# Column groups for the samples' values and the layer 1 queries, and a wait for the cached keys alone

## The diff under test

The cached values get a semaphore of their own and are issued after the small attention tables; the samples' scores wait for the keys alone. The samples' values of head group g go to PSUM rows 32 g to 32 g + 31 of one bank, and the three groups take turns, step by step. One VectorE operation scales all three, so the transposes are 2 in place of 6. The two halves of a query block of layer 1 go to PSUM rows 0 to 63 and 64 to 127 of a bank, taking turns; the bank alternates by head, and ScalarE moves both halves at once. A head's query rows then take 2 transposes in place of 4.

```diff
@@ -219,7 +219,7 @@
             places_at, ("cKT", [P, 2, 2, CKEYS]), ("cV", [P, 2, 7, HPG * HD]), ("S2", [P, 2, NG, T0]),
             ("pT", [P, 2, 2, NG * P]), ("Qd", [P, AC, NSR]), ("oT", [P, AC, 2, T1]), ("sbias", [NSR, SCOLS]),
             ("psT", [P, KBLOCKS, NSR]), ("pN", [P, NG, NSR]), ("dist", [P, NG, T0]), ("sel", [OWN0 + T1, 2 * T1]),
-            ("sO", [NSR, AW]))
+            ("sO", [NG * NSR, HPG * HD]))
         assert end <= places_at + 4 * S * BLK
         xr_at = cursor["at"]
         xr = place("xr", [P, 2, D])
@@ -299,7 +299,7 @@
         gains_loaded, x_loaded = sem("gains_loaded"), [sem(f"x_loaded{k}") for k in range(4)]
         mix_loaded, consts_loaded, rows_loaded = sem("mix_loaded"), sem("consts_loaded"), sem("rows_loaded")
         ident_loaded, x_rows_loaded = sem("ident_loaded"), sem("x_rows_loaded")
-        att_loaded, cache_loaded, gain_swapped = sem("att_loaded"), sem("cache_loaded"), sem("gain_swapped")
+        att_loaded, keys_cached, values_cached, gain_swapped = (sem(n) for n in ("att_loaded", "keys_cached", "values_cached", "gain_swapped"))
         landed = [sem(f"landed{r}") for r in range(PLACES)]
         v_half, q1_half = sem("v_half"), sem("q1_half")
         ones_set = sem("ones_set")
@@ -376,10 +376,10 @@
                 if name == "w_o":
 
                     sp.wait_ge(values_done, U1 * TOP)
-                    sp.dma_start(cKT[:], i["cacheKT"]).then_inc(cache_loaded, 16)
-                    sp.dma_start(cV[:], i["cacheV"]).then_inc(cache_loaded, 16)
+                    sp.dma_start(cKT[:], i["cacheKT"]).then_inc(keys_cached, 16)
                     for t, s in ((sbias, "sbias"), (dist, "dist"), (sel, "sel")):
                         sp.dma_start(t[:], i[s]).then_inc(att_loaded, 16)
+                    sp.dma_start(cV[:], i["cacheV"]).then_inc(values_cached, 16)
                 for b in range(blocks):
                     if room(n):
 
@@ -778,7 +778,7 @@
 
 
             pe.wait_ge(queries_placed, 1)
-            pe.wait_ge(cache_loaded, 16 * 2)
+            pe.wait_ge(keys_cached, 16)
 
             pe.wait_ge(hk_made, 4)
             for c in range(2):
@@ -855,22 +855,26 @@
             turn_prompts(0)
 
             pe.wait_ge(sT_moved, 1)
+            pe.wait_ge(values_cached, 16)
+            cached = [[(12 + b, b, 0) for b in range(2)], [(4 * b + n, b, 1 + n) for b in range(2) for n in range(4)],
+                      [(8 + 2 * b + n, b, 5 + n) for b in range(2) for n in range(2)]]
             for g in range(NG):
-                out = ps[0:NSR, 4 + g // 2, g % 2 * HPG * HD:(g % 2 + 1) * HPG * HD]
-
-                cached = [[(12 + b, b, 0) for b in range(2)], [(4 * b + n, b, 1 + n) for b in range(2) for n in range(4)],
-                          [(8 + 2 * b + n, b, 5 + n) for b in range(2) for n in range(2)]][g]
-                pe.matmul(out, pN[NEW0:NEW0 + NEW, g, :], vrow[NEW0:NEW0 + NEW, 0, g * HPG * HD:(g + 1) * HPG * HD], start=True, stop=False)
-                for n, b, blk in cached:
-                    last = pe.matmul(out, psT[:, n, :], cV[:, b, blk, :], start=False, stop=((n, b, blk) == cached[-1]))
+                pe.matmul(ps[g * NSR:(g + 1) * NSR, 4, 0:HPG * HD], pN[NEW0:NEW0 + NEW, g, :], vrow[NEW0:NEW0 + NEW, 0, g * HPG * HD:(g + 1) * HPG * HD],
+                          start=True, stop=False)
+            for step in range(len(cached[1])):
+                for g in range(NG):
+                    if step < len(cached[g]):
+                        n, b, blk = cached[g][step]
+                        last = pe.matmul(ps[g * NSR:(g + 1) * NSR, 4, 0:HPG * HD], psT[:, n, :], cV[:, b, blk, :], start=False,
+                                         stop=(step == len(cached[g]) - 1))
             last.then_inc(so_full, 1)
             turn_prompts(1)
             prompt_values(0)
             prompt_values(1)
 
-            pe.wait_ge(so_moved, 2)
-            for n in range(AC):
-                last = pe.transpose(ps[:, 7, n * NSR:(n + 1) * NSR], sO[:, n * P:(n + 1) * P], ident[0:NSR, 0:NSR])
+            pe.wait_ge(so_moved, 1)
+            for n in range(2):
+                last = pe.transpose(ps[:, 7, n * NG * NSR:(n + 1) * NG * NSR], sO[:, n * P:(n + 1) * P], ident[0:NG * NSR, 0:NG * NSR])
             last.then_inc(sO_turned, 1)
 
 
@@ -900,26 +904,23 @@
             def query1(h):
 
                 pe.wait_ge(hT1_made, 1)
-                for half in range(2):
-
-                    if h:
-                        pe.wait_ge(q1row_moved, 2 * h)
-                    r = arrived("peer_q1", 2 * h + half)
-                    weights = places(r).rearrange("p (j c f) -> p c j f", j=2, c=DC)
-                    for c in range(DC):
-                        last = pe.matmul(ps[0:T1, 4 + half, 0:256], hT1[:, c, :], weights[:, c],
+                if h >= 2:
+                    pe.wait_ge(q1row_moved, h - 1)
+                weights = [places(arrived("peer_q1", 2 * h + half)).rearrange("p (j c f) -> p c j f", j=2, c=DC) for half in range(2)]
+                for c in range(DC):
+                    for half in range(2):
+                        last = pe.matmul(ps[half * HALF:(half + 1) * HALF, 4 + h % 2, 0:256], hT1[:, c, :], weights[half][:, c],
                                          start=(c == 0), stop=(c == DC - 1))
-                    last.then_inc(q1_full if half else q1_half, 1)
+                        if c == DC - 1:
+                            last.then_inc(q1_full if half else q1_half, 1)
 
             def turn_query1(h):
 
-                pe.wait_ge(q1row_moved, 2 * h + 2)
+                pe.wait_ge(q1row_moved, h + 1)
                 if h >= 2:
                     pe.wait_ge(q1_moved, h - 1)
-                for half in range(2):
-                    for p in range(2):
-                        to, at = (p * 2 + half) * T1, (half * 2 + p) * P
-                        last = pe.transpose(ps[:, h % 2, to:to + T1], hrow[0:T1, h % 2, at:at + P], ident[0:T1, 0:T1])
+                for p in range(2):
+                    last = pe.transpose(ps[:, h % 2, p * P:(p + 1) * P], hrow[:, h % 2, p * P:(p + 1) * P], ident[:])
                 last.then_inc(q1T_full, 1)
 
             for h in range(2):
@@ -1157,10 +1158,6 @@
             act.activation(pN[NEW0:NEW0 + NEW], ps[NEW0:NEW0 + NEW, 7, 0:NG * NSR].rearrange("p (g r) -> p g r", g=NG), ACT.Copy).then_inc(sT_moved, 1)
             move_values(1, 2, 3)
             move_probabilities(0)
-
-            act.wait_ge(so_full, 1)
-            act.wait_ge(sm_out, 1)
-            act.activation(sO[:, 512:AW], ps[0:NSR, 5, 0:AW - 512], ACT.Copy, scale=stat[0:NSR, 27:28]).then_inc(so_moved, 1)
             move_probabilities(1)
             own = slice(0, 2 * T1)
             act.wait_ge(x2_full, AC // 2)
@@ -1169,11 +1166,10 @@
             root(7, stat[own, 36:37], stat[own, 35:36])
 
             def move_query1_rows(h):
-                for half in range(2):
-                    act.wait_ge(q1_full if half else q1_half, h + 1)
-                    act.wait_ge(root_known, 2)
-                    act.activation(hrow[0:T1, h % 2, half * 256:half * 256 + 256],
-                                   ps[0:T1, 4 + half, 0:256], ACT.Copy, scale=stat[0:T1, 37:38]).then_inc(q1row_moved, 1)
+                act.wait_ge(q1_half, h + 1)
+                act.wait_ge(q1_full, h + 1)
+                act.wait_ge(root_known, 2)
+                act.activation(hrow[:, h % 2, 0:256], ps[:, 4 + h % 2, 0:256], ACT.Copy, scale=stat[:, 37:38]).then_inc(q1row_moved, 1)
 
             def move_query1(h):
                 act.wait_ge(q1T_full, h + 1)
@@ -1540,10 +1536,11 @@
                 chain(dve.reciprocal(total, total))
                 dve.tensor_scalar(S2[:, pr], S2[:, pr], total, None, ALU.mult).then_inc(pp_out, 1)
             dve.wait_ge(sm_exp, 1)
-            dve.reciprocal(stat[0:NSR, 27:28], stat[0:NSR, 27:28]).then_inc(sm_out, 1)
+            for g in range(NG):
+                dve.reciprocal(stat[g * NSR:(g + 1) * NSR, 24:25], stat[0:NSR, 27:28]).then_inc(sm_out, 1)
             dve.wait_ge(so_full, 1)
-            dve.wait_ge(sm_out, 1)
-            dve.tensor_scalar(sO[:, 0:512], ps[0:NSR, 4, :], stat[0:NSR, 27:28], None, ALU.mult).then_inc(so_moved, 1)
+            dve.wait_ge(sm_out, NG)
+            dve.tensor_scalar(sO[:], ps[0:NG * NSR, 4, 0:HPG * HD], stat[0:NG * NSR, 24:25], None, ALU.mult).then_inc(so_moved, 1)
 
 
             for nth in range(2):
@@ -1561,7 +1558,7 @@
                 rows = slice(j * HD, (j + 1) * HD)
                 for c in range(2):
                     h = 2 * c + j
-                    src = ps[rows, 7, 0:AC * NSR].rearrange("p (g c r) -> p g c r", g=NG, c=2)[:, :, c, h * NW:(h + 1) * NW]
+                    src = ps[rows, 7, 0:AC * NSR].rearrange("p (c g r) -> p g c r", g=NG, c=2)[:, :, c, h * NW:(h + 1) * NW]
                     last = dve.tensor_copy(oT[rows].rearrange("p (g c) two t -> p g c two t", c=2)[:, :, c, :, W0:W0 + NW * SLOTS:SLOTS],
```

## The computation

```python
def dilated_attn_sample(q, k_new, v_new, cache, window, dil, slopes):
    keys = jnp.concatenate([cache[:, :, 0], k_new], axis=1)
    vals = jnp.concatenate([cache[:, :, 1], v_new], axis=1)
    ...
    kg, vg = keys[:, idx], vals[:, idx]
    s = jnp.einsum('bshe,bsthe->bhst', q, kg).astype(jnp.float32) * HD ** -0.5
    ...
    o = jnp.einsum('bhst,bsthe->bshe', p.astype(vg.dtype), vg)
    return o, lse.transpose(0, 2, 1)

def peer_block(h, w_q, sub_keys, u_tab, v_tab):
    T = h.shape[0]
    q = (h @ w_q).reshape(T, PEER_HEADS, 2, D_HALF)
    s = jnp.einsum('thpe,pke->thpk', q, sub_keys).astype(jnp.float32)
    ...
    coef = (g * jax.nn.gelu(a)).astype(h.dtype)
    return jnp.einsum('thk,thkd->td', coef, v_tab[expert])
```

## Where the time went without the edit

| what | before |
|---|---|
| median of 3 runs | 1102.68 us (1096.58 to 1108.3) |
| the profiled execution | 1103.44 us, span 1101.9 us |
| spans of the 8 cores | 1066.0 to 1101.9 us |
| PE busy | 825.6 us (75%) |
| DVE busy | 567.3 us (51%) |
| ACT busy | 387.9 us (35%) |
| POOL busy | 323.5 us (29%) |

### Profiler output for the unedited kernel

One profiled execution on the slowest core, in us unless ns is written; L12 is line 12 of the kernel. 1 busy time (PEld: TensorE's weight loads), 2 busy tenths in 40 slices (PEclk: granted clock), 3 DMA queues, 4 the chain that ended last, 5 costly groups with the idle time before them and its releaser, 6 DMA issues.

```text
span 1101.9 us, 12854 instructions; the slowest of 8 cores (1066.0 to 1101.9 us)
## 1 busy us (share of the span) xinstructions
PE 825.6 (75%) x3460; PEld 406.9 (37%) x3460; DVE 567.3 (51%) x1386; ACT 387.9 (35%) x1101; POOL 323.5 (29%) x307
## 2 busy tenths in 40 slices
PE   7999999577767677666566556689687799877763
PEld 6899745133332323211111011155233276533110
DVE  4531205546454545555655456655544332388975
ACT  4531002343332434333434234342433312255554
POOL 1100001443332333323323323333433000063782
PEclk8888888887776866655665566678765589998898
DMA  8996633999999999999999999999999587253563
GB/s 266 319 326 230 219 122 114 302 339 339 334 330 338 343 334 336 343 332 336 341 333 332 338 341 335 338 333 334 338 339 330 195 280 253 95 147 93 138 163 82
DMA packets 50663, 305.38 MB, mean 277 GB/s; under 512 B 12200, under 2 KB 12376, under 8 KB 14744
## 3 DMA queue, kind: packets, MB, share of 16 engines
q0 software_dynamic: 41344, 243.35, 66.9%
q1 hardware_dynamic: 9248, 61.21, 16.3%
HBM read 352.19 MB, written 2.65 MB: 322 GB/s over the span
## 4 chain that ended last, share of the span: by engine, by line
DMA 46%; PE 33%; DVE 8%; issue 7%; ACT 4%; POOL 2%; POOLq 0%; DVEq 0%; ACTq 0%; SPq 0%
DMA ring<-in_uv,expert 40%; PE ps L672 8%; PE ps L557 6%; PE ps L544 5%; DVE ring L1414 4%; DMA late<-in_uv,expert 4%; POOL ring L472 2%; PE ps L729 2%; PE ps L515 2%; PE ps L516 2%; PE ps L517 2%; DMA cV<-in_cacheV 2%; ACT diag L1069 1%; PE ps L579 1%; PE ps L887 1%
## 5 line engine op out<-in xcount | busy, mean ns | idle before, releaser
L672 PE MATMUL ps<-ring,diag 64*64 64x512 f32 (+1 forms) x1472 | 373.5, 845 | 232.6 <-ACT diag L1069 231.3
L472 POOL DMA_INDIRECT ring<-in_uv,expert x256 | 287.8, 1124 | 573.3 <-PE ps L672 405.7
L1414 DVE SCALAR_TENSOR_TENSOR ring<-ring,hrow 128x1024 f32<-128x1024 f32 x128 | 156.8, 1225 | 191.5 <-DMA ring<-in_uv,expert 187.5
L672 PEld LDWEIGHTS ps<-ring,diag 64*64 64x64 f32 (+1 forms) x1472 | 75.3, 169 | 484.7 <-issue 482.4
L1414 DVE SCALAR_TENSOR_TENSOR ring<-ring,qT 128x1024 f32<-128x1024 f32 x64 | 78.3, 1225 | 88.8 <-DMA ring<-in_uv,expert 84.4
L1061 ACT ACTIVATE coef<-coef,stat 128x1 f32<-128x1 f32 x128 | 37.6, 294 | 221.6 <-DVE ring L1414 200.8
L1061 ACT ACTIVATE coef<-coef 128x1 f32<-128x1 f32 x144 | 29.1, 202 | 182.8 <-DVE ring L1414 181.5
L1063 ACT ACTIVATE coef<-coef,gate 128x1 f32<-128x1 f32 x272 | 80.1, 294 | 26.3 <-ACT coef L1061 1.5
L1414 DVE SCALAR_TENSOR_TENSOR ring<-ring,hq 128x1024 f32<-128x1024 f32 x64 | 76.6, 1223 | 11.5 <-DMA ring<-in_uv,expert 10.5
L557 PE MATMUL ps<-ring,uT 128*128 128x512 f32 (+1 forms) x128 | 65.0, 666 | 0.0
L1069 ACT ACTIVATE diag<-ident,coef 128x128 f32<-128x128 f32 x128 | 51.4, 401 | 18.7 <-ACT coef L1063 0.4
(11 more groups left out here) (253 smaller groups left out, 952.8 us busy)
## 6 DMA issues: line engine op xcount, KB each, us to landing
late<-in_peer_q SPq DMA_DIRECT2D x13, 1024.0 KB, 7.3
ring<-in_w_in_v SPq DMA_DIRECT2D x8, 1024.0 KB, 23.9
ring<-in_w_in_u SPq DMA_DIRECT2D x8, 1024.0 KB, 30.9
ring<-in_w_out SPq DMA_DIRECT2D x8, 1024.0 KB, 9.8
ring<-in_uv,expert POOLq DMA_INDIRECT x256, 19.0
ring<-in_peer_q SPq DMA_DIRECT2D x3, 1024.0 KB, 4.8
late<-in_w_k SPq DMA_DIRECT2D x3, 1024.0 KB, 11.1
late<-in_w_v SPq DMA_DIRECT2D x3, 1024.0 KB, 11.5
```

The source lines that it names most:

```text
L472: pool.indirect_dma_start(places(slot(n)), None, i[f"uv{layer}"], bass.IndirectOffsetOnAxis(expert[:, u, k:k + 1], 0), bounds_check=limit, ...
L672: last = pe.matmul(ps[half * HALF:(half + 1) * HALF, to, :], diag[rows, n % DIAGS, cols], places(slot(n))[rows, at:at + 512], start=first, ...
L1414: dve.scalar_tensor_tensor(out=rows, in0=rows, scalar=1.0, in1=h, op0=ALU.mult, op1=ALU.mult, accum_out=coef[:, n:n + 1]).then_inc(dots_do ...
```

## Forecast, written ahead of the run

The prediction took TensorE's chain of matmuls after layer 0's last gathered row as the bound. Savings of 1.1 + 3.7 + 3.0 + 0.5 = 8.3 us took 1102.7 to about 1094.5 us, range 1087 to 1102.

## Timing with the edit

The edit saved 1.6% of the run time.

The changed kernel took 1082.94 us (median of 4 runs, 1079.75 to 1083.54) against 1101.26 us (1096.58 to 1108.3). The ratio is 0.9843, with a 95% interval of 0.9808 to 0.9878: faster by 1.6%, where 1094.5 us and a range of 1087 to 1102 had been given. Some executions of either kernel are some per cent longer, at a lower granted clock on the cores of one die, and every median from here on leaves them out. Timed again, the changed kernel took 1080.0 us (3 executions) beside 1094.7 us of the kernel before (10 executions), ratio 0.9859 (0.9815 to 0.9903). That is 14.7 us where the first pair gave 18.3; the two intervals overlap. In the profiled execution of the kernel before, cores 0, 1, 6 and 7 were granted 0.81 of the clock in the first 165 us. Whether the executions timed in the first pair had this too is not recorded.

The account below looks back on a forecast made before the run.

Parts of the forecast that it names:

- Waiting for them alone gives back 1.1 us: Layer 1's first score matmul: keys landed at 886.8, key blocks ended at 892.99, scores started at 894.10; 1.1 us saved.
- Samples' values, 3.7 us: Samples' value passes: three overlapping column groups, the longest of 16 cache passes, take 4.3 us instead of 8.0, saving 3.7.
- First head's queries, 3.0 us: First head's 32 query passes in layer 1: two overlapping column groups take 3.6 to 4.6 us instead of 7.1, saving about 3.0.
- The later heads: Later heads' query blocks lie beside routing on VectorE, which bounds that stretch, so they give only 0 to 1 us.
- The transfers of weights have slack: In the stretch where TensorE sets the time, weight transfers have slack, so the 8.3 us turns 1102.7 into about 1094.5.
- The base: The whole kernel's starting time, 1102.7 us, from which the forecast gain was taken to reach about 1094.5 us.
- forecast gain of 8.3 us: Sum over the chain: cache wait 1.1, samples' values 3.7, first head's queries 3.0 and later heads 0.5 us.
- The way to a slower time: Column-group matmuls with 128 rows fail to overlap, query moves lose 0.5 us, half clock in routing costs 4: about 1106 us.

## Looking back

### Why the forecast was right in kind and too small

The measured outcome is 1082.94 against 1101.26 us, ratio 0.9843, and 1080.0 against 1094.7 us when timed again. Its main cause is the attention pass, in which TensorE no longer stands still for the cached values, no longer runs at a lower clock behind that wait, and makes the samples' values on three column groups at once. From the first key block to the first gather of layer 1 the 8 cores took 80.8 to 86.8 us before and 70.8 after. With the wait, the values' order and the queries' order all put back, they took 78.7 to 86.4 us, and the kernel 1093.6 us where the one before took 1095.5. With the wait alone put back the kernel took 1086.6 us, against 1080.0 and 1082.9 of the changed kernel in its two sets: the largest single part.

- **"Waiting for them alone gives back 1.1 us": the step that failed.** The scores waited for the cached keys and values together, and the gain of waiting for the keys alone was read from core 6, the slowest core of that profile. That core made its key blocks in 13.3 us at a granted clock of 0.81, and they hid more of the values' transfer. The cores with these blocks at the full clock (11.1 us) stood still for 2.3 to 6.7 us, core 3 for 3.6 and core 2 for 6.4, and these two are the ones that end last in other executions. Putting the wait back cost 2.6 to 9.1 us up to the first gather of layer 1, and 3.7 to 6.6 us of the kernel's time. The term was three to six times too small.
- **The cost behind the wait was missed.** In the kernel before, in the 10 us after the wait, six of eight cores were granted 0.71 to 0.87 of the clock, and their first score group took 4.9 to 6.3 us in place of 3.6. (Cores 6 and 7 had 0.81 before the wait as well, and core 6 kept it; core 0 kept 1.00.) With the wait put back and 18 idle products on TensorE ahead of it, core 4 was granted 1.00 and took 3.62 us while transfers ran at 346 GB/s, so it was the clock and not the memory. With the wait put back alone, core 4 was granted 0.74 after 5.07 us of standing still and took 6.16 us. The Trainium skill, "TensorE: Matmul & The Clock Gate", section "HAM oscillation", describes a wait for a transfer that puts the following matmuls back at the low clock. These numbers of core 4 agree.
- **Samples' values, 3.7 us: right.** The samples' values on three column groups fell from 8.0 to 4.2 us. With the groups issued one after another again, that stage took 3.9 us more on every core and the kernel 1085.3 us. The longest group of 16 passes sets the length (28 passes in 3.65 us), as forecast. The Trainium skill, "TensorE: Matmul & The Clock Gate", section "Why this matters for your kernels", gives 2.38 times for three equal groups of 32 columns. Here the groups are unequal (4, 16 and 8) and the cached passes gained 6.4 / 3.65 = 1.75 times.
- **First head's queries, 3.0 us: right on TensorE, hardly seen at the end.** The two halves of the block on two column groups took 3.67 us in place of 7.09, and the first gather of layer 1 came 3.4 us sooner after the queries began. With the halves in sequence the first gather came 2.6 us later and the kernel took 1083.0 us, 0 to 2.9 us more, which the scatter does not separate from nothing. The later heads, put at 0 to 1 us, showed on cores 4 to 7 alone, where the first value sum then came some 4 us later; these cores do not end last.
- **"The transfers of weights have slack" held, but the gathers have none.** The attention pass of the changed kernel took the same 70.8 us on every core, and core 3 waited for no weight in it. Cores 2 and 3 set the end. From first gather to last value sum core 3 needed 206.4 us before and 210.4 after, at 326 and 319 GB/s on average; with all three parts put back it needed 207.8. So 2.7 to 4 of the saved microseconds were given back there. The Trainium skill, "HBM Reference", section "Specifications (TRN2)", says that the two cores of a domain share its bandwidth and puts each at about 358 GB/s. Cores 2 and 3 both ran at 334 to 340 GB/s in the long part of this stretch, before and after, which agrees in kind. In its first 30 us core 3 moved 326 GB/s while core 2 moved 228 before, and 291 against 338 after, so its neighbour may have taken a larger share. Why the stretch grew is open.
- **The base was off.** The sum was taken from 1102.7 us, while the kernel before took 1094.7 and 1095.5 us in later timings. The changed kernel came out 2.9 us lower as well when timed again, so 3 to 4 of the 18.3 us may not be the change; the intervals of the two ratios do not decide it. From a base of 1095, the same forecast gain of 8.3 us would have given 1087.
- **The way to a slower time did not happen.** It asked that matmuls on column groups with all 128 rows do not overlap. They overlap almost fully (7.09 to 3.67 us for two groups).

The account of core 3, from the kernel with all three undone to the changed one: first key block to first score matmul 17.6 - 11.0 = 6.6 us, scores to output projection 37.9 - 31.6 = 6.3, queries to first gather 17.0 - 14.4 = 2.6, gathers 207.8 - 210.5 = -2.7. The sum is 12.8 us; the medians of the two kernels are 1093.55 - 1080.04 = 13.5 us apart, on two different chips.

### What to carry to other kernels

A semaphore that covers two transfers makes the first user wait for the later one; giving each its own was the largest gain here, 3.7 to 6.6 of 1083 us. Read the length of such a wait on every core: the slowest core of a profile may be slow for another reason, and its slowness hides the wait. A wait of TensorE costs more than its length if the granted clock is lower after it (on core 4, 5.07 us of wait and 6.16 - 3.62 = 2.5 us in the first score group), so look at the granted clock of the next 10 us too. A shorter time to the gathers was worth less at the end, as the gathers then took longer.

### What the runs showed of the hardware

- The granted clock behind standstills of similar length differed. In the kernel before, core 0 stood still for 2.29 us and core 4 for 2.40, and their scores took 3.59 and 5.29 us. Core 5 stood still for 2.52 us with the wait put back, and core 6 for 2.51 with the wait and the idle products, and theirs took 3.59 and 5.29 us.
- Two halves of a query block on separate column groups, issued strictly one after the other, took 6.29 us, where on the same columns they took 7.09 and in turn on separate ones 3.67. That the second half begins before the first has drained would fit, but is not shown.
- In the first 165 us, four cores of one execution (0, 1, 6 and 7) were granted 0.81 and the others 0.98 to 0.99. It is not a mixture of full and half clock: all 96 matmuls of core 6's key blocks, again at 0.81, took 303 to 343 ns, against 275 to 308 on core 0 at the full clock. It took two cores of each die. Core 6, in the stretches 14 to 62 and 62 to 110 us:

```profile
14.00:62.00 48.00, 47.99 (x184) 39.50 (x183) 26.42 (x39) 23.84 (x33) 8.02 (x15) 0.81 1.00 319
62.00:110.00 48.00, 48.00 (x233) 47.48 (x232) 9.89 (x24) 12.90 (x33) 2.66 (x5) 0.81 0.81 274
```
